# Experts of a mixture-of-experts layer in plain fp32 on column groups, with items sized by load

### What is the reference?

```python
logits = (hf @ router).astype(jnp.float32)              # 256 x 8
top_v, top_i = lax.top_k(logits, 2)
top_w = jax.nn.softmax(top_v, axis=-1)
gates = jnp.sum(jax.nn.one_hot(top_i, 8) * top_w[..., None], axis=-2)
for e in range(8):                                      # w1, w3: 1024 x 3584; w2: 3584 x 1024
    y = y + gates[:, e:e+1] * ((silu(hf @ w1[e]) * (hf @ w3[e])) @ w2[e])
```

### Which lines change?

All expert work is plain fp32; nothing is split, and the three-product form is gone from the experts (it stays elsewhere). An item is cut into **parts** of 64 or 32 tokens:

- a part of 64 keeps its matmuls on two groups of 64 columns, which now hold the two halves of the weights' columns (`b`);
- a part of 32 has four groups of 32 columns: two for `b`, and two for even and odd tiles of the contraction, whose sums DVE adds afterwards (`both_rows`), before silu and before the product; for w2 the scatter adds them;
- each half of weights is multiplied by all parts of its item, one part after the other.

Items: expert 0 first with 96 tokens (64 + 32), then caps by load: 160 (64 + 64 + 32) for the largest, 96 for the next three, 64, 32 and 32. The order is 96, 32, 160, 32, 96, 96, 64, 96, and only the last is in a loop with the spares (cap 96). With the loads above (expert 0: 76; then 133, 78, 77, 68, 53, 16, 11) no load is over its cap: 8 items and no spare. The weights have 12 places: five more in `region`. In the two items of 32 the tokens fill 16 and 11 columns of 32.

```diff
-LIGHT_CAP = 64
-SPARE = 4
-SLOT_PLACE = (0, 5, 1, 6, 2, 3, 4, 7)
+SPARE = 5
+PLACE_CAPS = (96, 160, 96, 96, 96, 64, 32, 32)
+SLOT_PLACE = (0, 6, 1, 7, 2, 3, 5, 4)
+PLACES = 12
+GROUPS = (one(0, MIDDLE, (0, 1), (2, 3), (4, 5), (6, 7)),
+          one(1, SMALL, (0,), (2,), (4,), (7,)),
+          one(2, LARGE, (0, 1, 6), (2, 3, 7), (4, 5, 4), (0, 1, 6), (0, 1, 3)),
...
+                if count is not None:
+                    sp.wait_ge(s_half_used, count)
+                sp.dma_start(dst, src).then_inc(place_in[p], 16)
...
+            def gather(g, grp):
+                pe.wait_ge(s_select_ready, g + 1)
...
+                    mm = group(psum[:, b, at:at + cap], [(h_tok[:, t, k * P:(k + 1) * P], pick[:, t, 0:cap]) for t in range(2)])
+            def scatter(flushed, n_parts, banks):
...
+                for j in range(4):
+                    for p in range(n_parts):
+                        for half in range(2):
+                            rows = slice(64 * half, 64 * half + 64)
+                            mm = pe.matmul(psum[:, banks[2 * half + j // 2], T * (j % 2):T * (j % 2) + T],
+                                           ye[p][rows, j * P:(j + 1) * P], putT[rows, p, :],
+                                           start=(p == 0), stop=(p == n_parts - 1))
...
-                            if light is None:
-                                mm = product(bank(to), [(x_hi[:, k, :], x_lo[:, k, :], w[0][:, i, :], w[1][:, i, :])], start, stop)
-                            else:
-                                mm = pe.matmul(psum[light_rows(to), to, :], x_full[:, k, :], plain[:, 512 * i:512 * i + 512],
-                                               start=start, stop=stop)
+                        for q in own:
+                            _, pw, _, slot0 = parts[q]
+                            to = (grp.up3 if mat else grp.up1)[q]
+                            for i, k in enumerate(ks):
+                                for b in range(2):
+                                    moving = w[:, i, width * b:width * b + width]
+                                    if pw == 64:
+                                        mm = pe.matmul(psum[64 * b:64 * b + 64, to, 0:width], x_full[:, k, slot0:slot0 + 64],
+                                                       moving, start=(k == 0), stop=(k == KT - 1))
+                                    else:
+                                        r = 32 * b + 64 * (k % 2)
+                                        mm = pe.matmul(psum[r:r + 32, to, 0:width], x_full[:, k, slot0:slot0 + 32],
+                                                       moving, start=(k < 2), stop=(k >= KT - 2))
...
+            def both_rows(to, b, width):
+                dve.tensor_copy(cross_sum[0:64, to, 0:width], psum[64:128, b, 0:width])
+                dve.drain()
+                return dve.tensor_tensor(cross_sum[0:64, to, 0:width], psum[0:64, b, 0:width], cross_sum[0:64, to, 0:width], ALU.add)
```

More of the change, by code:

```diff
@@ new lines, in sub_block, with block_of_tile, parts, of_member @@
+def sub_block(block):
+    return 512 if block < UP_BLOCKS - 1 else 256
+def block_of_tile(i):
+    return min(i // 8, UP_BLOCKS - 1)
+LARGE, MIDDLE, LOW, SMALL = (64, 64, 32), (64, 32), (64,), (32,)
+@dataclass(frozen=True)
+class Group:
+    first: int
+    members: tuple
+    up1: tuple
+    up3: tuple
+    turn: tuple
+    down: tuple
+    scatter: tuple
+    gathered: tuple
+    turn_after: tuple
+    put_parts: int
+    def parts(self):
+        out, at = [], 0
+        for j, widths in enumerate(self.members):
+            for i, w in enumerate(widths):
+                out.append((j, w, 64 * i, at))
+                at += w
+        return out
+    def of_member(self, j):
+        return [p for p, part in enumerate(self.parts()) if part[0] == j]
+    def cap(self):
+        return sum(sum(m) for m in self.members)
+    def per_bank(self):
+        fit = 512 // self.cap()
+        return next(n for n in (8, 4, 3, 2) if n <= fit)
+    def order(self):
+        out = []
+        for block in range(UP_BLOCKS):
+            for j in range(len(self.members)):
+                out += [(j, 8 * block + m) for m in range(block_halves(block))]
+        return out + [(j, m) for j in range(len(self.members)) for m in range(UP_HALVES, HALVES)]
+    def at(self, j, m):
+        return self.order().index((j, m))
+    def small_parts(self):
+        return [p for p, part in enumerate(self.parts()) if part[1] == 32]
+    def up_done(self, j, block, mat):
+        return self.at(j, 8 * block + block_halves(block) // 2 * (mat + 1) - 1)
+    def event(self, block, p):
+        return block * len(self.parts()) + p
+    def cross(self, block, p):
+        small = self.small_parts()
+        return block * len(small) + small.index(p)
+    def turn_at(self, block, p):
+        return self.up_done(self.parts()[p][0], block, 1) + self.turn_after[p]
+    def turn_before(self, block, p):
+        own = self.event(block, p)
+        users = [self.event(b, q) for b in range(block + 1) for q in range(len(self.parts())) if self.turn[q] == self.turn[p]]
+        return max((u for u in users if u < own), default=None)
+    def downs(self):
+        return self.at(0, UP_HALVES)
@@ new lines, with before, events_of, crosses_of @@
+LAST = one(7, MIDDLE, (0, 1), (2, 3), (4, 5), (6, 7))
+TAIL = (0, 1, 4, 5, 2, 3, 6, 7)
+FLUSH_AT, ADD_AT, PUT_AT, PUT_SB_AT, SELECT_AT, GATHER_AFTER = 1, 3, 4, 5, 12, 5
+def before(count, n=len(GROUPS)):
+    return sum(count(g) for g in GROUPS[:n])
+def events_of(g):
+    return UP_BLOCKS * len(g.parts())
+def crosses_of(g):
+    return UP_BLOCKS * len(g.small_parts())
+def halves_of(g):
+    return HALVES * len(g.members)
+STATIC_HALVES = before(halves_of)
+LOOP_PLACES = [(STATIC_HALVES + j) % PLACES for j in range(7)]
@@ L96 @@
+STATIC_USES = [len(range(p, STATIC_HALVES, PLACES)) for p in range(PLACES)]
 ADA_BANKS = (4, 5)
@@ L130, in landed, with landed2 @@
     return 16 * sum(parts(m) for m in range(n % RING, n + 1, RING))
+def landed2(n):
+    return 16 * sum(parts(m) for m in range(n % RING, N_FIRST, RING)) + 16 * (n // RING + 1)
 QUARTER, SPLIT = SLOT // 4, 4
-QUARTERS, UP_QUARTERS = 4 * PER_EXPERT, 4 * UPS
 HALF = SLOT // 2
[L139 to L157, removed]
 FU_PAIR = 4
@@ L1936, in _ @@
                 dve.memset(slot_place[:, t:t + 1], float(place))
-            for t in range(N_ITEMS + 1):
-                heavy = t < N_EXPERTS and SLOT_PLACE[t] < N_HEAVY
-                dve.memset(heavy_off[:, t:t + 1], float(LIGHT_CAP) if heavy else 0.0)
             dve.wait_ge(s_small_in, 64)
```

747 lines of the change are left out of this document (386 added, 361 removed).

### What does the profiler show before the change?

How to read it: one execution, slowest core, us unless ns; L and a number is a source line. 1 busy time by engine, 2 the same in 40 slices (tenths; PEclk the granted TensorE clock), 3 DMA queues, 4 the chain that set the end, 5 groups by cost and what they waited for, 6 DMA issues and landing times.

```text
span 2444.9 us, 30631 instructions
## 1 busy us (share of the span) xinstructions
PE 2300.5 (94%) x11294; PEld 1681.8 (69%) x11294; DVE 1315.6 (54%) x1999; ACT 968.4 (40%) x1410; POOL 57.2 (2%) x93
## 2 busy tenths in 40 slices
PE   6999899999889799999999999999999999999997
PEld 3557688888445688358735888887333678788997
DVE  4796532345224588129714989896111367634554
ACT  4124322244214376028514878785000233403443
POOL 0000000000040000000000000000000300000000
PEclk8999999999999899999999999999999999999999
DMA  9893323322220399999899999898999422224441
GB/s 385 330 356 102 98 78 102 103 95 74 67 76 34 105 341 341 378 416 371 336 397 413 377 339 364 330 372 326 404 412 411 175 103 104 104 104 163 182 172 52
DMA packets 170926, 580.12 MB, mean 237 GB/s; under 512 B 7744, under 2 KB 32448, under 8 KB 148032
## 3 DMA queue, kind: packets, MB, share of 16 engines
q1 hardware_dynamic: 170672, 578.12, 62.8%
q0 software_dynamic: 144, 0.52, 0.1%
HBM read 577.57 MB, written 1.05 MB: 237 GB/s over the span
## 4 chain that ended last, share of the span: by engine, by line
PE 79%; DVE 8%; DMA 7%; DVEq 3%; issue 2%; ACT 1%; SPq 0%; ACTq 0%
PE psum L818 16%; PE psum L819 16%; PE psum L820 16%; PE psum L811 14%; DMA ring<-in_o_exp_w 6%; PE psum L1192 5%; PE psum L1206 3%; DVE region L2017 2%; PE psum L834 1%; DVEq L2020 1%; PE psum L1159 1%; PE psum L1149 1%; DVE region_r L2346 1%; DVE rstd L1875 1%; PE psum L1146 1%
## 5 line engine op out<-in xcount | busy, mean ns | idle before, releaser
L818 PE MATMUL psum<-region_r 128*128 128x512 f32 (+1 forms) x2072 | 768.6, 371 | 41.2 <-DVE region_r L2346 14.6
L819 PE MATMUL psum<-region_r 128*128 128x512 f32 (+1 forms) x1976 | 720.1, 364 | 0.0
L820 PE MATMUL psum<-region_r 128*128 128x512 f32 (+1 forms) x1976 | 719.8, 364 | 0.0
L818 PEld LDWEIGHTS psum<-region_r 128*128 128x128 f32 x2072 | 395.1, 191 | 122.3 <-issue 31.3
L2346 DVE TENSOR_TENSOR region_r<-ring,region_r 128x1024 fp32r<-128x1024 f32 x360 | 433.0, 1222 | 58.5 <-ACT region_r L1697 40.9
L1697 ACT ACTIVATE region_r<-ring 128x1024 fp32r<-128x1024 f32 x360 | 380.0, 1061 | 136.4 <-PE psum L820 118.2
L820 PEld LDWEIGHTS psum<-region_r 128*128 128x128 f32 x1976 | 376.2, 190 | 59.7
L819 PEld LDWEIGHTS psum<-region_r 128*128 128x128 f32 x1976 | 376.8, 191 | 56.0
L1192 PE MATMUL psum<-ring,region 128*64 128x512 f32 x768 | 200.6, 600 | 16.6 <-DMA ring<-in_o_exp_w 16.5
L811 PE MATMUL psum<-H,ring 128*128 128x256 f32 (+1 forms) x656 | 155.4, 394 | 6.1 <-ACT H L1485 6.1
L811 PE MATMUL psum<-region,ring 128*128 128x256 f32 (+1 forms) x592 | 140.4, 398 | 12.6 <-DVE region L2158 9.6
(11 more groups left out here) (356 smaller groups left out, 2138.5 us busy)
## 6 DMA issues: line engine op xcount, KB each, us to landing
ring<-in_o_exp_w SPq DMA_DIRECT2D x324, 1024.0 KB, 7.6
H<-in_o_exp_w SPq DMA_DIRECT2D x54, 1024.0 KB, 7.5
ring<-in_w_ada SPq DMA_DIRECT2D x24, 2048.0 KB, 10.2
ring<-in_w_ff SPq DMA_DIRECT2D x16, 2048.0 KB, 8.1
ring<-in_e_ffn_w SPq DMA_DIRECT2D x22, 1024.0 KB, 7.8
ring<-in_w_in SPq DMA_DIRECT2D x10, 2048.0 KB, 8.0
region<-in_e_w_in SPq DMA_DIRECT2D x4, 2048.0 KB, 14.9
ring<-in_e_ffn_w SPq DMA_DIRECT2D x4, 2048.0 KB, 7.9
```

What stands on the lines that cost most here:

```text
L818: pe.matmul(out, a_hi, b_hi, start=first, stop=False)
L819: pe.matmul(out, a_hi, b_lo, start=False, stop=False)
L820: mm = pe.matmul(out, a_lo, b_hi, start=False, stop=last)
```

### How fast was the old version?

| | |
|---|---|
| median of 3 runs | 2447.69 us (2445.62 to 2450.97) |
| span of the profiled execution | 2444.9 us |
| the expert stage in it, first product to last | 850.14 to 1904.15 us |
| issues of expert weights | 324 + 54 = 378, 1 MB each |
| PE busy | 2300.5 us (94%) |
| DVE, ACT busy | 1315.6 us (54%), 968.4 us (40%) |

### Did it help?

The edit saved 2.4% of the run time.

| | before | after |
|---|---|---|
| median of four runs, us | 2447.8 (2445.6 to 2451.0) | 2389.2 (2385.4 to 2393.8) |
| span of the profiled execution, us | 2444.9 | 2387.6 |
| stage, first product to the end of the last item, us | 850.15 to 1904.17 = 1054.0 | 845.08 to 1849.07 = 1004.0 |

After / before is 0.9762, with a 95% interval of 0.9748 to 0.9775. Forecast were 2394 us, a span of 2391.3 and a stage of 1008.1. Items are numbered 0 to 7 in the order in which they run.

What follows compares the result with a forecast made beforehand. Heavy items were bound by PE's three products, light ones by memory. First product 842.5 plus items 1008.1 ends the stage at 1850.6, 53.6 us less; span 2391.3, with the median 2.8 above, gives 2394 us, range 2340 to 2447.

Steps and rivals of the forecast that it cites:

- the ninth item: Expert stage: the old kernel's one spare item disappears, 378 issues becoming 336; it is worth 107 us of transfers.
- the price of a part of 32 from 16 records at the kernel's start: Expert halves: four groups cost 0.108 us a record, plus 0.14 us paid once, so 8 records take 1.00 us.
- The extras listed for the item of 160: Item of 160: turning, gather, scatter, `put`, division changes and last block, beside 193.6 us for 42 halves; 211.8 in all.
- the 2.5 us that I gave to the item behind: Item after an item of 32: it starts on empty places and so takes 2.5 us more.
- the 0.9 us for changes of division around the other blocks: Each item: changes of division around seven blocks (gather, scatter, turning and the like) cost about 0.9 us.
- The start: Stage start: gather slightly earlier, then only ACT's 0.60 us copy; first product about 842.5, a gain of 7.6 us.
- Scatter: Scatter of two parts: 32 records in pairs on two row halves and two PSUM banks, 3.5 us, or 7 if unpaired.
- DVE at a turn: Items of 96: the forecast is wrong if PE waits for DVE's product of w1 and w3 at a turn.
- Free switches: Rival, expert halves: changing the array's division costs nothing, 57 us less, 2337 us; chance 0.15.
- Lower clock and serial scatters: Rival: items of 32 run at half clock, +15 us each, and four scatters do not pair, 3.5 each: 2438; chance 0.20.
- Groups of 32 one after the other: Rival, expert halves: a 32 part costs 1.87 us instead of 1.00, 183 us more in five items: 2577; chance 0.12.
- The list of items: Rival: the list is not shortened; one spare would add 137 us and show 378 issues; chance almost nothing.

Runs made afterwards that it cites:

- the turned order: Changed kernel with the parts taken in reverse order in every second half of weights: 2367.7 us, 0.9679 of before.
- seven places: Changed kernel with its 12 places kept, but a transfer starting only when at most six others are unread: 2430.3 us, 0.9922 of before.
- the run with the extra matmuls: Changed kernel plus one unread 512-column matmul on the whole array after each of halves 8 to 27 in the items of 32: 2391.9 us.
- the run that forces it: Changed kernel with both contraction tiles of a half on the same pair of groups, so two groups of 32 alternate, not four: 2570.6 us (one run).

### Why was the prediction right?

The mechanism held: PE bounds the items of 96 and 160 at the forecast price of a half, the transfers bound those of 32, and the ninth item is gone. The end of the stage was forecast at 1850.6 and came at 1849.07. Behind it the old kernel took 2444.9 - 1904.17 = 540.7 us and the new one 538.5; I had carried it over unchanged. The median lies 1.6 us over the profiled span, for 2.8 in the forecast. That the stage's sum came within 4 us is partly luck: the items of 32 and 64 took 14.4 us more than forecast and the five items that PE bounds 18.6 less. The terms:

| term | forecast, us | measured, us |
|---|---|---|
| a half with parts of 64 and 32 | 2.87 | 2.87 (1.87 + 1.00) |
| first product | 842.5 | 845.08 |
| items of 96 | 135.5, 139.5, 137, 137 | 134.1, 132.9, 134.6, 134.7 |
| item of 160 | 214.3 | 208.4 |
| items of 32 | 80, 80 | 85.8, 86.0 |
| item of 64 | 84.8 | 87.4 |
| sum | 1008.1 | 1004.0 |

Two sums in the forecast are not what their terms give. The extras listed for the item of 160 make 212.7 and not 211.8, so 0.9 us is left out there; and at half speed the 50 us of PE work in an item of 32 would be 100 and not 96.

**A half.** The step that carried most weight, the price of a part of 32 from 16 records at the kernel's start, holds to 0.01 us, though the neighbours are 64 wide and two contraction tiles alternate. The Trainium skill (TensorEngine Tiling (Array Packing), Key Properties) says that a change of the tiling mode drains the engine; the runs agree, at 0.15 us for each change that the turned order removed. The other page of the Trainium skill that I weighed (TensorE: Matmul & The Clock Gate, Part 3: Packing small matmuls — row/col tiling) lets loads overlap only where the row group differs. No run supports that for column groups: 8 records on four groups took 1.00 us with all their loads, and the 1.84 us on two groups came with the same number of loads.

**Items of 32: mis-sized by 6 us each.** I let 12 places stand filled when PE leaves the item ahead, and counted 30 transfers of 2.55 us and 3.5 us around them. The times of issue and landing in the trace say otherwise. PE reached item 1 at 979.1. The tenth of its halves landed at 978.8; the next two landed at 981.5 and 986.1, because they were issued at 976.7 and 979.5, when the last places came free. A transfer needs about 5 us even with nothing ahead of it: of the 336, 18 were issued after the one ahead had landed, and they took 4.7 to 6.3 us, median 5.0. The item ends with the first product of item 2, whose half landed at 1064.9: 33 transfers behind the tenth, at (1064.9 - 978.8) / 33 = 2.61 us. With seven places the same reading gives five landed halves (the fifth at 980.2) and 38 transfers to 1078.8, 2.60 us each. So two places are always under way, and 33 transfers stand where I put 30: these two, and the first half of the item behind. The rate of the earlier trace rows was right: from 986.1 on, the 31 halves landed 2.54 us apart, and the mean of 2.61 comes from the first two, which took 7.3 us together. Part of the error is only bookkeeping: the 2.5 us that I gave to the item behind, for its empty places, are spent ahead of its first matmul and stand in the item of 32. The four items 1 to 4 took 513.1 us for 513.8 forecast.

**The item of 160, 5.9 us under.** 42 halves at 3.58 + 1.00 are 192.4, for 193.6. The scatter in it is that of item 1 with one part, and took 1.93 us for 3.5. 2.5 us are the ones just named. Turning took 8.0 us for 9.0. Against these, the first 16 records took 1.6 us more at the lower clock, for which I had no term. The last block's halves of 256 columns, for which I had allowed 1 us an item, cost nothing more, as the chain in item 0 shows (one block of each part now is 16 records of half the length):

```profile
928.37 1.88 PE psum L1297 x16
930.25 1.00 PE psum L1301 x16
```

That allowance, and 0.3 us of the gather (3.69 for 4.0), are 1.3 of the 2.3 to 2.4 us by which the last items of 96 came in under 137. The rest is mostly the 0.9 us for changes of division around the other blocks: their own times, from start to start, add up with the 42 halves to the whole item, and nothing is left for that term. Item 4, with 132.9 for 139.5, has these 2.4 us, the 2.5 of empty places, and 1.7 more because the scatter in it, too, is that of an item with one part.

**Item 0: two errors that cancel.** I gave it 2 us for a lower clock at the start; its first half took 1.94 + 1.00 us, at the full clock. Later it has a stretch that I had not foreseen (clock 0.58 from 954 to 960, PE busy all the time), at its gather and behind it:

```profile
949.48 4.46 PE psum L914 x32
953.94 3.61 PE psum L1320 x8
```

The gather usually takes 3.7 us and such a block 1.87; with the block of the 32 part behind them, 3.3 us were lost. Without them, as in the run with the extra matmuls, item 0 takes 130.8 us. Such stretches fall in different items from one profile to the next, and what brings them on is not settled.

**The item of 64.** PE had 84.7 us of work, as forecast (84.8), and 2.6 us of waits that I had excluded. With the same two places less and the first half of the next item to wait for, 33 transfers of 2.55 us are 84, which nearly match its work.

**The start, 2.6 us late.** The steps were right (no DVE behind the tables, then ACT alone), the clock was not. The timeline of the changed kernel:

```profile
837.83 6.23 PE L914 MATMUL psum<-region 128*128 128x96 f32 x32 [1.08 <-DVE region L2362]
...
844.16 0.87 ACT L1812 ACTIVATE region<-psum 128x384 f32<-128x384 f32 x2 [8.25 <-PE psum L914]
```

The gather began 0.23 us earlier than before, at 837.83 for 838.06, and took 6.23 us with fewer columns, where the old one took 3.76. The stretch from 838 to 844 has a clock of 0.59; in the four microseconds ahead it was 0.50 already. The old kernel had 1.00 in both places, and I had taken that over unseen. It is no accident of this profile: in those of the six other runs of the new form the same gather took 5.4 to 6.9 us and the first product came between 843.1 and 847.9, while the run without the ninth item, in the old form, has 3.76 again. What lowered the clock is not settled.

**Scatter.** A pair does run together. In item 1 of the changed kernel:

```profile
981.04 3.65 PE psum L1234 x32
...
1233.22 3.69 PE psum L914 x32
```

32 records of the scatter (L1234) take 3.65 us, where 16 took 3.65 in the earlier trace rows. L914 is a gather, in item 2.

**DVE at a turn.** This was what I had named as able to break the forecast. The waits of PE in the stage, by what it waited for (us in all, times, longest):

```profile
PE psum L1260 <- DVE region L2526: 2.0, 3, 0.7
```

Three short waits are all that PE spends on it.

**The rivals.** Free switches: out, since the turned order would then have gained nothing, and it gained 21.5 us. Lower clock and serial scatters: the clock did fall, to 0.80 and 0.78 in the items of 32, but the price did not come. With the clock down PE was still idle for 20 of 86 us, so these items did not grow; for that, the clock would have had to stay at its lower level throughout. What the clock cost, it cost where PE is the limit: 1.6 us at the head of the item of 160, 3.3 in item 0, 2.5 in the first gather. The scatters pair. Groups of 32 one after the other: out, and its price confirmed at 2571 by the run that forces it. The list of items: 336 issues.

### What carries over to other kernels?

Price the form of the work and the count of the work apart: here one item less was worth 107.4 us and the new form of the others cost 49.0, and the sum hid both. Where the array's division alternates, turn the order of the parts in every second round, and where items bound by memory and items bound by PE follow each other, let their pieces alternate; buffers between them carry no more than their own number, less those in flight. Price an item that waits for memory by the landings from the last one that it finds to the first one of the item behind.

### What did the runs show of the hardware that was not expected?

- Two row groups with their own PSUM banks run side by side: 32 plain fp32 records in 3.65 us, 16 in 1.93, where the old form took 3.65 for 16.
- Four column groups of 32 take 1.00 us for 8 records of 512 columns, two groups 1.84 us, with the same matmuls.
- 16 records of 256 columns on groups of 32 take 1.00 us, like 8 of 512: shorter records cost nothing here.
- The granted clock stood at 0.73 to 0.81 in items of 32 while PE was busy for three quarters of the time, and at 1.00 in the item of 64 at the same rate of transfers. More work for PE in the same items raised it to 0.92 to 1.00, and the rate of the transfers stayed.
- Stretches at the lower clock also fell where PE was busy all the time: 0.58 from 954 to 960 us in item 0 of the changed kernel, 0.55 from 1233.6 to 1240.0 us in the run with the extra matmuls, each behind a gather and at a cost of 3.3 us.
